# S5 preparation by power rows in small GpSimd pieces, and VectorE's running sums in a PSUM bank

## The chip, the cores and the metric

The kernel runs on one core of a Trainium2 chip. The metric is the time of one execution on the device, in microseconds (us). Beside it there is one profiled execution, whose trace names every instruction with its start, its duration and what it waited for. The engines are TensorE (PE in the rows), VectorE (DVE), ScalarE (ACT), GpSimd (POOL) and SyncE (SP), which only issues loads. A queue is the list of transfers that one engine has issued.

## What is computed

A network of three layers in two blocks over 256 rows of width 1024, all in fp32. The first layer mixes by a convolution beside a retention, the second by an S5 state space with a gated output, the third by three attention branches. Each layer has an FFN. Scales, shifts and gates ("modulation") of the first two layers come from a vector `c`.

```python
c_act = jax.nn.silu(c)
for layer in range(2):
    mod = (c_act @ ada_w[layer] + ada_b[layer])[:, None, :]        # 1024 x 6144 a layer
    shift_m, scale_m, gate_m, shift_f, scale_f, gate_f = jnp.split(mod, 6, axis=-1)
    h = rmsnorm(x, norm_g[layer, 0]) * (1 + scale_m) + shift_m
    mix = conv_retention(h) if layer == 0 else s5(h)
    x = x + gate_m * mix
    h = rmsnorm(x, norm_g[layer, 1]) * (1 + scale_f) + shift_f
    x = x + gate_f * (jnp.square(jax.nn.relu(h @ w_fc1[layer])) @ w_fc2[layer])

# conv_retention: a 31-tap convolution over 512 channels beside the heads
a = a_val * jax.nn.sigmoid(a_gate)
a = lax.conv_general_dilated(a, conv_w, feature_group_count=512, padding='SAME')

# s5: per direction and per group of 16 channels a complex diagonal state of 64
dt = jnp.exp(log_step)[..., None]; mag = jnp.exp(lr * dt)
ab_re, ab_im = mag * jnp.cos(li * dt), mag * jnp.sin(li * dt)      # A
den = lr * lr + li * li; nr, ni = ab_re - 1.0, ab_im
f_re, f_im = (nr * lr + ni * li) / den, (ni * lr - nr * li) / den  # B is scaled by f
```

The S5 scan is not run step by step. Its states are handled in blocks of four steps, so that what is needed ahead of it are the products of `b` with the powers of A (the input weights), of `c` with the powers of A (the output weights), the response inside a block (the "lags"), and tables of cosines and sines of A's angle over the 64 blocks. None of that depends on the data `x`; it is computed on the chip while the first layer runs.

## The kernel before

**Jobs.** TensorE works through a list of jobs in an order written out by hand (`job_order`). `av` to `va` are the projections of the first layer, `cv0` and `cv1` the 8 taps of the convolution that TensorE takes, `rot`, `sc`, `ro`, `rr` the retention, `g0` and `g1` its gates, `mu` and `var` the layernorm of the convolution, `wo0` the output projection, `ms1` the mean squares of the norm ahead of the FFN, `f1.0.0` to `f1.0.15` fc1 and `f2.0` fc2 (eight steps b of 2 panels each). Then comes the S5 layer. A job waits for a bank of PSUM to be free (six rotate, `BANKS`; the seventh and eighth take the side jobs) and for its operands.

**Weights.** SyncE loads panels of 2 MB into a ring of three slots. From `f1.0.0` on each panel is split: ACT writes its high part (`split_high`, L919), VectorE its low part (`split_low`, L1432, 2048 elements a time), and TensorE runs three products per tile instead of one (names with `_split`).

**Modulation.** 24 chunks (`ada0` to `ada23`) of 512 columns. For each, VectorE adds up eight slabs of the weight times `c` (`ada_acc`: L1377 begins with a tensor_scalar, L1380 goes on seven times with scalar_tensor_tensor, all into `ada_acc` in SBUF). Then TensorE adds up over the partitions (`one,ada_acc`). Chunk loads from 4 on are issued by ACT. The load of chunk 7 waits in ACT's queue until chunk 5 is summed, and ACT's copies of `va0` and `va1` (L956) stand behind it; `g0` needs the bank they free.

**Convolution.** VectorE takes 23 taps (`DVE_TAPS`), four channel groups of 256 columns: L1486 begins a sum, L1489 goes on 22 times for each, in two halves of 44. It stands between chunk 4 and the rotary steps, and chunk 5 comes behind them.

**S5 preparation.** VectorE makes A, `f` and their like from 64-column scalars (`s5_scalars`, L1331 to L1353). GpSimd squares a rotation seven times (L695 to L702) and builds eight tables by doubling (L715 to L731). Then, for each of eight sets k, it forms the input weights in four steps (`powers` L738 and L741, `total` L746), loads the next set's `s_bc` (L774), and forms the output weights in five steps (L777, L779, and `powers` and `total` again), which go to memory (L794). TensorE turns the input weights of a set round with 64 transposing matmuls (jobs `wtk.0`, `wtk.1`, names `ident,tabw`); ACT copies them out and writes them to memory. Job `klk` (32 matmuls on `prep`) makes the lags of set k; ACT copies them (L988). TensorE waits for GpSimd by `tab_step`. `wt` and `kl` jobs are laid between the others by the tables `WT_AFTER`, `KL_AFTER`, `SIDE_WT` and `SIDE_KL`: `kl4` behind `f1.0.15`, sets 5 to 7 in fc2.

## Time and profile before

| | us |
|---|---|
| median of 3 runs | 1221.7 |
| lowest and highest | 1219.84, 1222.26 |
| span of the profiled execution | 1222.1 |
| TensorE busy in it | 1181.8 (97%) |
| VectorE | 856.5 (70%) |
| ACT | 531.9 (44%) |
| GpSimd | 434.5 (36%) |
| moved by DMA | 258.18 MB, mean 211 GB/s |

The profiled execution is one more run of the same kernel, and its span lies within the times of the others. A row of the timeline gives the start, the time from there to the end of the last instruction in the row, the engine, the line, the operation with its operands, and in brackets how long the engine stood idle ahead of it and what released it. A row of the groups gives the busy time of all instructions of a kind and the mean of one in ns. A row of the windows gives, for a stretch of time, its length, the busy time of each engine with the number of its instructions, the granted clock of TensorE as a share of full speed, and the busy share and the rate of the DMA engines.

### The profile page before, as it was taken

The page shows a single profiled execution, that of the slowest core. Times are in us where ns is not written, and L with a number is a line of the kernel's source. Part 1 is how long each engine was busy: PE and PEld are TensorE (multiplying, and loading weights), DVE is VectorE, ACT ScalarE, POOL GpSimd, SP SyncE. Part 2 cuts the span into 40 slices and gives each one's busy share as a digit, 9 for nine tenths or more (in the row PEclk, how much of TensorE's full clock was granted, in tenths as well). Part 3 has the DMA queues.
Part 4 walks back from the last instruction along what each step waited for, and adds up shares of the span by engine and source line. Part 5 has one row for each costly group of instructions (what it writes and reads, how often), then busy time and mean ns, then how long its engine had stood idle before and what let it go on. Part 6 is the DMA issues. An engine that isn't in the chain of part 4 may idle for free.

```text
span 1222.1 us, 24460 instructions
## 1 busy us (share of the span) xinstructions
PE 1181.8 (97%) x10684; PEld 1113.0 (91%) x10684; DVE 856.5 (70%) x953; ACT 531.9 (44%) x675; POOL 434.5 (36%) x575
## 2 busy tenths in 40 slices
PE   6899999999999987999999999999999999999998
PEld 5786788999899977999999999898889999999998
DVE  5699898877679489847896343758885566666633
ACT  2130243543234254436454333466488535444331
POOL 7999689999989526400000001000000031000000
PEclk9899999999999999999999999999999999999999
DMA  9982777988887565374655455444333454545541
GB/s 346 395 329 104 243 257 263 360 301 324 324 313 269 213 234 194 119 256 152 233 181 188 159 205 181 160 143 145 132 136 129 151 182 164 195 154 203 190 159 66
DMA packets 112122, 258.18 MB, mean 211 GB/s; under 512 B 5120, under 2 KB 8848, under 8 KB 111888
## 3 DMA queue, kind: packets, MB, share of 16 engines
q1 hardware_dynamic: 83056, 196.18, 45.1%
q10 hardware_dynamic: 25504, 46.81, 10.8%
q0 software_dynamic: 3456, 13.63, 2.9%
q8 instruction: 84, 1.38, 0.5%
q14 instruction: 22, 0.18, 0.0%
HBM read 241.93 MB, written 14.68 MB: 210 GB/s over the span
## 4 chain that ended last, share of the span: by engine, by line
PE 69%; POOL 15%; issue 2%; DVE 1%; ACT 0%; DMA 0%; DVEq 0%; POOLq 0%
PE bank L1987 69%; POOL tabw L741 6%; POOL tabw L738 3%; POOL prep L746 3%; POOL tabw L746 1%; POOL tabw L777 1%; POOL tabw L779 0%; DMA prep<-in_s_bc 0%; POOL tabw L758 0%; PE bank L2560 0%; POOL s_wout L794 0%; DVE h_in L1408 0%; POOL memory_kv L774 0%; ACT prep L1076 0%; ACT ada_slot_split L919 0%
## 5 line engine op out<-in xcount | busy, mean ns | idle before, releaser
L1987 PE MATMUL bank<-squares_split,ring_split 128*128 128x256 f32 x1056 | 299.4, 284 | 0.0
L1987 PEld LDWEIGHTS bank<-squares_split,ring_split 128*128 128x128 f32 x1056 | 203.4, 193 | 0.0
L1380 DVE SCALAR_TENSOR_TENSOR ada_acc<-ada_slot,cact,ada_acc 128x512 f32<-128x512 f32 x150 | 134.8, 899 | 5.1
L1987 PE MATMUL bank<-ada_slot_split,ring_split 128*128 128x256 f32 x432 | 122.3, 283 | 0.0
L1432 DVE TENSOR_TENSOR ring_split<-ring,ada_slot_split 128x2048 fp32r<-128x2048 f32 (+1 forms) x31 | 70.1, 2264 | 55.8 <-ACT ada_slot_split L919 55.8
L1987 PE MATMUL bank<-big_split,ring_split 128*128 128x256 f32 x352 | 99.5, 283 | 0.0
L831 POOL TENSOR_TENSOR y_cat<-y_cat,tmp 128x512 f32<-128x512 f32 x8 | 10.7, 1339 | 235.8 <-DVE tmp L1891 235.8
L817 POOL TENSOR_TENSOR squares<-squares 128x512 f32<-128x512 f32 x4 | 5.5, 1384 | 240.7 <-ACT squares L1137 194.5
L1987 PE MATMUL bank<-big_split,ada_slot_split 128*128 128x256 f32 x296 | 84.9, 287 | 0.0
L1987 PEld LDWEIGHTS bank<-ada_slot_split,ring_split 128*128 128x128 f32 x432 | 82.9, 192 | 0.0
L1432 DVE TENSOR_TENSOR ring_split<-ring,tabw_split 128x2048 fp32r<-128x2048 f32 x22 | 50.4, 2291 | 41.3 <-ACT tabw_split L919 41.3
L1987 PE MATMUL bank<-h_in,ring 128*128 128x256 f32 x320 | 73.7, 393 | 4.4 <-ACT big L956 2.8
L919 ACT ACTIVATE ada_slot_split<-ring 128x2048 fp32r<-128x2048 f32 (+1 forms) x31 | 58.2, 1883 | 45.0 <-PE bank L1987 29.0
L1987 PEld LDWEIGHTS bank<-h_in,ring 128*128 128x128 f32 x320 | 63.1, 198 | 14.0 <-issue 4.9
L1987 PE MATMUL bank<-big_split,tabw_split 128*128 128x256 f32 (+1 forms) x264 | 74.7, 283 | 0.0
L1987 PE MATMUL bank<-h_in_split,ada_slot_split 128*128 128x256 f32 x256 | 72.5, 283 | 0.0
L1432 DVE TENSOR_TENSOR ring_split<-ring,y_cat_split 128x2048 fp32r<-128x2048 f32 x21 | 52.1, 2483 | 28.4 <-ACT y_cat_split L919 28.4
L1432 DVE TENSOR_TENSOR ring_split<-ring,tmp_split 128x2048 fp32r<-128x2048 f32 x20 | 48.3, 2417 | 27.8 <-ACT tmp_split L919 27.8
L1987 PEld LDWEIGHTS bank<-big_split,ring_split 128*128 128x128 f32 x352 | 67.4, 192 | 0.0
L1987 PE MATMUL bank<-squares_split,tmp_split 128*128 128x256 f32 x208 | 60.4, 290 | 2.7 <-DVE h_in_split L1424 2.7
L1987 PE MATMUL bank<-squares_split,y_cat_split 128*128 128x256 f32 x208 | 59.5, 286 | 0.0
L1987 PE MATMUL bank<-squares_split,tabw_split 128*128 128x256 f32 x208 | 59.1, 284 | 0.0
(440 smaller groups left out, 3865.6 us busy)
## 6 DMA issues: line engine op xcount, KB each, us to landing
ring<-in_w_fc SPq DMA_DIRECT2D x32, 2048.0 KB, 8.8
ada_slot<-in_ada_w ACTq DMA_DIRECT2D x20, 2048.0 KB, 11.3
ring<-in_w_in SPq DMA_DIRECT2D x18, 2048.0 KB, 8.3
ring<-in_w_ffn_gate SPq DMA_DIRECT2D x5, 2048.0 KB, 7.9
ring<-in_w_ffn_up SPq DMA_DIRECT2D x5, 2048.0 KB, 7.8
ring<-in_w_ffn_down SPq DMA_DIRECT2D x5, 2048.0 KB, 7.9
ring<-in_w_out SPq DMA_DIRECT2D x4, 2048.0 KB, 8.2
ring<-in_w_branch SPq DMA_DIRECT2D x3, 2048.0 KB, 8.0
```

The source lines that it names most:

```text
L738: step(pool.tensor_tensor(part.rearrange("p (d m c) -> p d m c", d=2, m=8), before, real[:, n_].rearrange("p (d q) r -> p d (q r)", d=2).u ...
L741: step(pool.tensor_tensor(both[:, 128 * d:128 * d + 128].rearrange("p (q r c) -> p q r c", q=4, r=2), one_way(view, steps, e - 1, d)[:, :, ...
L746: step(pool.tensor_tensor(by_step(view, n, steps, e), x_parts[:, 0:256].rearrange("p (d m c) -> p d m c", d=2, m=8), x_parts[:, 256:512].r ...
L777: step(pool.tensor_tensor(x_parts[:, 0:256].rearrange("p (n r c) -> p n r c", n=8, r=2), c_in[k % 2], f_re[:, n_].unsqueeze(3).broadcast_t ...
L817: pool.tensor_tensor(squares_[:, 0:2, :], squares_[:, 0:2, :], squares_[:, 2 * c:2 * c + 2, :], ALU.add).then_inc(s("summed"), 1)
L831: pool.tensor_tensor(merged, merged, tmp3[:, 2 * p:2 * p + 2, :], ALU.add).then_inc(s("summed"), 1)
L919: act.activation(high, whole, ACT.Copy).then_inc(s("w_high"), 1)
L1380: stt(acc, w[:, slab, :], cact[:, slab:slab + 1], acc, ALU.mult, ALU.add)\
L1432: tt(low, whole, high.bitcast(F32), ALU.subtract).then_inc(s("w_low"), 1)
L1987: return pe.matmul(*args, skip_group_check=True, **kw)
```

## The change

1. **Powers of A.** GpSimd computes A to A⁴ itself in 17 short steps (`POWER_STEPS`), and lays them out in `by_row`. A new job `axt` behind `ada1` transposes these (four transposes of 128 x 128). ACT copies the result and writes it to memory (`s_power_rows`). GpSimd reads it back for each set so that a row of powers stands in every partition that needs it. With a second new load for each set, the `b` weights in the turned layout (`s5_b`, 512 KB, made with the other input arrays), the input weights come out of GpSimd in the layout that `wt` made: the `wt` jobs, ACT's copies of them and their writes are gone, and GpSimd writes them itself. `s_bc` shrinks from 512 to 384 KB.
2. **Pieces.** A set is 48 GpSimd instructions: 24 of 128 elements (X, the input weights), 24 of 160 (C, the output weights), instead of 32, most of 128 to 256. Waits between them come by groups. C of set k still waits for the job `kl` of set k − 1.
3. **Tables by sines.** VectorE makes the angles of all tables (`s5_angles`, 16 operations, in place of `s5_scalars`), ACT their sines and cosines behind the sigmoid of `ag0` (sets 0 and 1 of four) and the copy of `q0` (sets 2 and 3), and writes them out. GpSimd's squarings and doublings are gone. The scalars `f` and `den` are made by GpSimd (27 steps, up to `SCALAR_STEPS`) and by four links of VectorE.
4. **Running sums in PSUM.** The seventh bank, until now that of the `kl` jobs and of chunks 0 and 2, is `partial`: VectorE's sums of the chunks from 4 on and of the convolution taps run there, and only the last operation of each writes to SBUF.
5. **Order.** `kl0` goes ahead of `var`, `kl1` behind `ada7`, `kl2`, `kl3`, `kl4` behind `f1.0.1`, `f1.0.6`, `f1.0.12`, `kl5` and `kl6` behind steps 0 and 3 of fc2 (`kl0` to `kl4` share the eighth bank with the chunks now). The identity matrix is the third load on SyncE's queue instead of a late one; `s5_scal` has 64 columns more.

```diff
-WT_AFTER = {4: 2, 9: 3, 13: 4}
-KL_AFTER = {2: 1, 7: 2, 11: 3, 15: 4}
+KL_AFTER = {1: 2, 6: 3, 12: 4}
-SIDE_WT = {1: 5, 3: 6, 5: 7}
-SIDE_KL = {2: 5, 4: 6}
+SIDE_KL = {0: 5, 3: 6}
...
+        partial = bank[BANKS]
...
+            load_rows()
+            pool.dma_start(tabw[:, 1024:2048], a["s5_b"][0]).then_inc(s("rows_in"), 16)
             pool.dma_start(bc[0], a["s5_bc"][0]).then_inc(s("bc_in0"), 16)
             for k in range(8):
-                if k:
-                    job_wait(pool, f"wt{k - 1}.1")
...
-                for e in range(1, 4):
-                    pool.wait_ge(s("tab_step"), done)
-                    powers(x_pow, 128, 4, e, k, a_re, a_im)
-                    done += 3
-                    pool.wait_ge(s("tab_step"), done)
-                    total(x_pow, 128, 4, e)
-                    done += 1
+                pool.wait_ge(s("rows_in"), 32 * (k + 1))
+                settled()
+                for n in range(8):
+                    step(tt(x_part[:, n], x_b[:, n, ::-1, :], x_pow[:, n, 1:2, :].broadcast_to([P, 2, 64]), ALU.mult))
+                settled()
+                for n in range(8):
+                    step(tt(x_b[:, n], x_b[:, n], x_pow[:, n, 0:1, :].broadcast_to([P, 2, 64]), ALU.mult))
+                settled()
+                for r, op in ((0, ALU.subtract), (1, ALU.add)):
+                    for n in range(0, 8, 2):
+                        step(tt(x_b[:, n:n + 2, r, :], x_b[:, n:n + 2, r, :], x_part[:, n:n + 2, r, :], op))
                 if k:
                     job_wait(pool, f"kl{k - 1}")
                     pool.wait_ge(s("wout_out"), 16 * k)
+                settled()
+                pool.dma_start(win_d[k], tabw[:, 1024:2048]).then_inc(s("win_out"), 16)
                 if k < 7:
+                    k_next[0] = k + 1
+                    load_rows()
                     pool.dma_start(bc[(k + 1) % 2], a["s5_bc"][k + 1]).then_inc(s(f"bc_in{(k + 1) % 2}"), 16)
...
+                for n in halves:
+                    step(tt(out_re[:, n], c_re[:, n], by_re[:, n], ALU.mult))
...
+                for n in halves:
+                    step(tt(c_part[:, n], c_im[:, n], by_re[:, n], ALU.mult))
+                if k < 7:
+                    pool.wait_ge(s("win_out"), 16 * (k + 1))
+                    pool.dma_start(tabw[:, 1024:2048], a["s5_b"][k + 1]).then_inc(s("rows_in"), 16)
+                settled()
+                for n in halves:
+                    step(tt(out_im[:, n], out_im[:, n], c_part[:, n], ALU.subtract))
...
+                if n == 0:
+                    job_wait(act, "axt")
+                    act.activation(rowed, ps("axt")[:, :].rearrange("p (j g s) -> p j g s", j=4, g=2), ACT.Copy).then_inc(s("s5a"), 1)
...
                 act.activation(a_sig[:, 2 * j:2 * j + 2, :], ps2(f"ag{j}"), ACT.Sigmoid).then_inc(s("agsig"), 1)
+                if j == 0:
+                    for i in range(4):
+                        table_sines(i)
+                    for i in range(2):
+                        table_cosines(i)
...
+                for i, (v, k, n) in enumerate(TABLE_SETS):
+                    both = v.rearrange("p (k c f) -> p k c f", k=n, c=2)
+                    angle, spare = both[:, :, 0], both[:, :, 1]
+                    tt(angle.rearrange("p k (n t) -> p k n t", n=8),
+                       turn4[:, 8 * k:8 * k + 8 * n].rearrange("p (k n) -> p k n", k=n).unsqueeze(3).broadcast_to([P, n, 8, 64]),
+                       steps64.unsqueeze(1).unsqueeze(1).broadcast_to([P, n, 8, 64]), ALU.mult).then_inc(s("angle"), 1)
+                    dve.wait_ge(s("angle"), 4 * i + 1)
+                    ts(spare, angle, ROUND, None, ALU.add).then_inc(s("angle"), 1)
...
+                run = accb[:, 512 * (k % 2):512 * (k % 2) + 512] if k < EARLY_ADA else partial[:, :]
...
-                        ts(acc, w[:, slab, :], cact[:, slab:slab + 1], None, ALU.mult).then_inc(s("ada_part"), 1)
+                        if k > EARLY_ADA:
+                            dve.wait_ge(s("ada_acc"), k)
+                        ts(run, w[:, slab, :], cact[:, slab:slab + 1], None, ALU.mult).then_inc(s("ada_part"), 1)
                     else:
                         dve.wait_ge(s("ada_part"), links + i)
-                        stt(acc, w[:, slab, :], cact[:, slab:slab + 1], acc, ALU.mult, ALU.add)\
+                        stt(run if i < n - 1 else acc, w[:, slab, :], cact[:, slab:slab + 1], run, ALU.mult, ALU.add)\
...
-                            stt(conv[:, i, :], src, w, conv[:, i, :], ALU.mult, ALU.add).then_inc(s("conv"), 1)
+                            stt(run if tap < DVE_TAPS - 1 else conv[:, i, :], src, w, run, ALU.mult, ALU.add).then_inc(s("conv"), 1)
```

TensorE's row between `rr1` and the first split matmul of `f1.0.0`. `squares,inv` is `var` (x4) and `ms1` (x8), `y_cat,ring` the output projection, `prep` or `prep,early` a `kl` job, `ident,tabw` a `wt` job. Before:

```order
L1987 MATMUL bank<-h_in,ring 128x256 x16
L1987 MATMUL bank<-squares,inv 128x256 x4
L1987 MATMUL bank<-y_cat,ring 128x256 x32
L1987 MATMUL bank<-one,ada_acc 128x1 x4
L1987 MATMUL bank<-ident,tabw 64x64 x32
L1987 MATMUL bank<-y_cat,ring 128x256 x16
L1987 MATMUL bank<-one,ada_acc 128x1 x4
L1987 MATMUL bank<-y_cat,ring 128x256 x16
L1987 MATMUL bank<-prep 32x64 x16
L1987 MATMUL bank<-one,ada_acc 128x1 x4
L1987 MATMUL bank<-squares,inv 128x256 x8
L1987 MATMUL bank<-ident,tabw 64x64 x32
```

Now:

```order
L2026 MATMUL bank<-h_in,ring 128x256 x16
L2026 MATMUL bank<-prep 32x64 x16
L2026 MATMUL bank<-squares,inv 128x256 x4
L2026 MATMUL bank<-y_cat,ring 128x256 x32
L2026 MATMUL bank<-one,ada_acc 128x1 x4
L2026 MATMUL bank<-prep,early 32x64 x16
L2026 MATMUL bank<-y_cat,ring 128x256 x16
L2026 MATMUL bank<-one,ada_acc 128x1 x4
L2026 MATMUL bank<-y_cat,ring 128x256 x16
L2026 MATMUL bank<-one,ada_acc 128x1 x4
L2026 MATMUL bank<-squares,inv 128x256 x8
```

Two `kl` jobs stand here instead of one, earlier, and both `wt` jobs are gone. (The order counts a matmul once where the trace has it as two instructions.)

VectorE's row from the end of the scalars through the convolution's first half. `ada_acc` is a chunk's sum, `big` the convolution's input and sum. Before:

```order
L1353 TENSOR_SCALAR early<-prep 128x64
L1377 TENSOR_SCALAR ada_acc<-ada_slot,cact 128x512
L1380 SCALAR_TENSOR_TENSOR ada_acc<-ada_slot,cact,ada_acc 128x512 x7
L1476 TENSOR_TENSOR big<-bank,big 128x2x256
L1486 TENSOR_SCALAR big<-big,cols 128x256 x2
L1489 SCALAR_TENSOR_TENSOR big<-big,cols 128x256 x44
```

Now, with the last of the four groups of angles in front:

```order
L1379 TENSOR_TENSOR squares<-prep 128x2x512
L1383 TENSOR_SCALAR squares<-squares 128x2x512
L1385 TENSOR_SCALAR squares<-squares 128x2x512
L1387 TENSOR_TENSOR squares<-squares 128x2x512
L1413 TENSOR_SCALAR bank<-ada_slot,cact 128x512
L1416 SCALAR_TENSOR_TENSOR bank<-ada_slot,cact,bank 128x512 x6
L1416 SCALAR_TENSOR_TENSOR ada_acc<-ada_slot,cact,bank 128x512
L1512 TENSOR_TENSOR big<-bank,big 128x2x256
L1524 TENSOR_SCALAR bank<-big,cols 128x256 x2
L1527 SCALAR_TENSOR_TENSOR bank<-big,cols,bank 128x256 x42
L1527 SCALAR_TENSOR_TENSOR big<-big,cols,bank 128x256 x2
```

The order is the same; the running sum has moved from `ada_acc` and `big` to `bank`, and 16 operations on angles stand where 23 small ones stood.

GpSimd's row for set 0, the new one alone (`tabw` holds the powers, `b` and a part sum, `prep` the output weights):

```order
L766 TENSOR_TENSOR tabw<-tabw 128x128 x8
L769 TENSOR_TENSOR tabw<-tabw 128x128 x8
L773 TENSOR_TENSOR tabw<-tabw 128x2x64 x8
L778 DMA s_win<-tabw 128x1024
L754 DMA tabw<-s_power_rows 128x1x1024
L782 DMA early<-in_s_bc 128x768
L790 TENSOR_TENSOR prep<-prep,early 128x2x80 x4
L792 TENSOR_TENSOR prep<-prep,early 128x2x80 x4
L794 TENSOR_TENSOR tabw<-prep,early 128x160 x4
L797 TENSOR_TENSOR prep<-prep,tabw 128x2x80 x4
L800 TENSOR_TENSOR tabw<-prep,early 128x160 x4
L803 DMA tabw<-in_s_b 128x1024
```

Behind these come four more pieces (L806) and the write of the output weights; all eight sets run like this, where each had seven rounds of powers and totals, every round waiting for the one before.

## Rows read from the trace of the kernel before

**Rows 1.** The page's first part: busy time, share, instructions of each engine

```profile
PE 1181.8 (97%) x10684; PEld 1113.0 (91%) x10684; DVE 856.5 (70%) x953; ACT 531.9 (44%) x675; POOL 434.5 (36%) x575
```

**Rows 2.** Windows: window, length, busy PE, PEld, DVE, ACT, POOL; clock, DMA, GB/s

```profile
600.00:800.00 200.00, 200.00 (x1536) 190.12 (x1535) 118.83 (x116) 84.19 (x85) 5.15 (x4) 1.00 0.52 185
```

**Rows 3.** Waits of TensorE: line waited for, us in total, times, longest

```profile
PE bank L1987 <- ACT big L956: 2.8, 1, 2.8
PE bank L1987 <- DVE h_in_split L1424: 2.7, 1, 2.7
PE bank L1987 <- POOL prep L746: 2.1, 1, 2.1
PE bank L1987 <- DVE ada_acc L1380: 1.6, 1, 1.6
...
PE bank L1987 <- POOL tabw L746: 0.4, 1, 0.4
```

**Rows 4.** Windows: the stretch behind TensorE's wait at 129.6

```profile
132.80:136.20 3.40, 3.40 (x9) 2.70 (x8) 3.29 (x6) 0.00 (x0) 3.24 (x6) 0.50 1.06 415
```

**Rows 5.** Timeline of TensorE at `g0`, `wt0`, the first split matmul, and `kl7`

```profile
132.31 8.83 PE L1987 MATMUL bank<-h_in,ring 128*128 128x256 f32 x32 [2.76 <-ACT big L956]
...
172.98 2.08 PE L1987 MATMUL bank<-ident,tabw 64*64 64x64 f32 x64
175.00 7.17 PE L1987 MATMUL bank<-y_cat,ring 128*128 128x256 f32 x32
...
199.78 0.35 PE L1987 MATMUL bank<-squares_split,tmp_split 128*128 128x256 f32 x1 [2.67 <-DVE h_in_split L1424]
...
415.70 0.65 PE L1987 MATMUL bank<-prep,memory_kv 128*32 128x64 f32 x32
```

**Rows 6.** Timeline of ACT: its copies of `va0` and `va1`

```profile
131.56 1.09 ACT L956 ACTIVATE big<-bank 128x512 f32<-128x512 f32 x2 [28.92 <-DVE ada_acc L1380]
```

**Rows 7.** Timeline of VectorE: norm 0, chunk 4, chunk 5

```profile
35.63 3.22 DVE L1411 SCALAR_TENSOR_TENSOR h_in<-x_res,gs,bank 128x256 f32<-128x256 f32 x8
...
54.55 0.48 DVE L1377 TENSOR_SCALAR ada_acc<-ada_slot,cact 128x512 f32<-128x512 f32 x1 [7.90 <-DMA ada_slot<-in_ada_w]
...
124.20 6.91 DVE L1380 SCALAR_TENSOR_TENSOR ada_acc<-ada_slot,cact,ada_acc 128x512 f32<-128x512 f32 x7
```

**Rows 8.** Windows of one line of VectorE alone: L1489, then L1432

```profile
60.00:122.00 62.00, 49.93 (x88) 1.00 0.60 220
...
210.00:400.00 190.00, 59.09 (x23) 0.99 0.87 315
```

**Rows 9.** Groups by line of VectorE and of GpSimd

```profile
L1411 DVE SCALAR_TENSOR_TENSOR h_in<-x_res,gs,bank 128x256 f32<-128x256 f32 x16 | 6.8, 475 | 0.1
L1588 DVE TENSOR_TENSOR big_split<-big,squares_split 128x1024 fp32r<-128x1024 f32 x4 | 6.8, 1696 | 0.0
...
L1411 DVE SCALAR_TENSOR_TENSOR h_in<-x_res,gs,rstd 128x256 f32<-128x256 f32 x8 | 3.7, 477 | 0.0
...
L741 POOL TENSOR_TENSOR tabw<-prep,early 128x128 f32<-128x128 f32 x64 | 50.9, 815 | 0.0
```

**Rows 10.** Timeline: GpSimd in a quiet stretch and beside a split of VectorE

```profile
192.28 0.76 POOL L741 TENSOR_TENSOR tabw<-tabw,early 128x128 f32<-128x128 f32 x2
...
196.50 0.62 POOL L738 TENSOR_TENSOR tabw<-prep,early 128x256 f32<-128x256 f32 x1
...
218.37 2.29 DVE L1432 TENSOR_TENSOR ring_split<-ring,big_split 128x2048 fp32r<-128x2048 f32 x1 [0.60 <-ACT big_split L919]
...
218.45 2.69 POOL L738 TENSOR_TENSOR tabw<-tabw,early 128x256 f32<-128x256 f32 x1
```

**Rows 11.** Windows: a stretch of the first FFN

```profile
210.00:240.00 30.00, 30.00 (x326) 29.57 (x324) 27.64 (x23) 16.24 (x19) 29.12 (x27) 1.00 1.01 353
```

**Rows 12.** GpSimd's DMA issues as a group; issues from 190 to 420 us to landing

```profile
L774 POOL DMA_DIRECT2D prep<-in_s_bc x3 | 1.8, 603 | 0.0
...
prep<-in_s_bc POOLq DMA_DIRECT2D x3, 512.0 KB, 6.1
```

440 lines of the change are left out of this document (220 added, 220 removed), and 4 rows, old and new, of the table jobs.

## The prediction

> **What bounds the kernel now.** Read the busy times first. TensorE works 97% of the span; no other engine reaches 71% [rows 1]. The stretch from 600 to 800 us shows what this means: TensorE is busy all of 200.00 us, at full clock [rows 2]. Work on other engines is then worth only what TensorE waits for, and TensorE's own instructions are worth their full time. So the second view is the list of what TensorE waited for. Four of its lines belong to places that the change touches: 2.8 us for ACT's copy `big` (L956), 2.7 for VectorE's `h_in_split` (L1424), 2.1 for GpSimd's `prep` (L746) and 0.4 for its `tabw` (L746) [rows 3]. The third view is the granted clock behind such waits. Behind the three longer ones (at 132.3, 199.8 and 308.9 us) it is 0.50 for about 3.4 us, with TensorE busy throughout; the first of the three is shown [rows 4]. 0.50 is the lower of the two levels (1.2 instead of 2.4 GHz), so each such stretch does 1.7 us of full-speed work and costs another 1.7 us. Behind GpSimd's wait of 0.4 us I count no such cost.
>
> The prices are then: 2.8 + 1.7 at `g0`, 2.7 + 1.7 before the first FFN job, 2.1 + 1.7 at `kl4`, 0.4 at `wt7`, and the time of the `wt` jobs themselves: 64 matmuls `bank<-ident,tabw` a set, 2.08 us [rows 5].
>
> **The start: +0.7.** `s5_scal` grows by 32 KB, and the identity matrix (64 KB) now comes before the first chunks. Full DMA engines move 353 GB/s [rows 11], so 96 KB cost 0.3 us. The four transposes of `axt` stand between `ada1` and `ada2`. They have 128 columns each, at most 0.5 us in all, and TensorE waits there for VectorE's sums today (1.6 us in its list) [rows 3]. I count them at nothing; without that cover they cost 0.5. ACT's copy of them stands ahead of the first norm's root, on which TensorE's first projections hang. Two 512-element copies of ACT take 1.09 us [rows 6], one 0.55, and I take 0.4 of it for the path.
>
> **`g0`: −4.5.** TensorE's `g0` needs ACT's copies of `va`. ACT stood 28.92 us in its queue behind the load of chunk 7, which waits until VectorE has summed chunk 5 [rows 6]. So VectorE decides, and its row has to be added up from 38.8 us on. Removed: 23 scalar steps up to 46.65, and then 7.90 us without work until chunk 4 had landed [rows 7]. Added: `s5_angles`, which goes over 4096 elements twice with a TENSOR_TENSOR and twice with a TENSOR_SCALAR. A TENSOR_TENSOR of 2048 takes 2.29 [rows 10], so 8192 take 9.2. A TENSOR_SCALAR of 512 takes 0.48 [rows 7], so 8192 take at most 7.7. Four small links take about 1. Together 17.9, and chunk 4 begins at 56.7 instead of 54.55: +2.1. Half of the added work fills time in which VectorE stood.
>
> The convolution's 88 links take 49.93 us now [rows 8], 0.57 each, beside a GpSimd that works all the time. What is one worth with its running sum in PSUM? The nearest row is L1411: the same operation on the same 256 elements, one operand in `bank`, 8 of them in 3.22 us, 0.40 each [rows 7]. 88 × 0.40 = 35.4: −14.5. The links that begin a sum may each lose up to 0.2 us: +1.0 for four of the convolution and one of the chunk. In all −11.4: chunk 5 is summed at 119.7 instead of 131.1 (124.20 + 6.91 [rows 7]). From there ACT needs some 1.5 us to free `g0`, and TensorE arrives at 132.31 − 2.76 = 129.6 [rows 5]. So 8 us of the 11.4 may fail before it waits. The wait and the slow clock behind it go; next in line is TensorE's own row. ACT gets 16 steps of sines, squares and dumps behind `ag0` and `q0`; ACT is busy 44% of the span [rows 1] and had those 28.92 us free behind them, so they cost nothing.
>
> The Trainium skill would price the links otherwise ("VectorE: DVE Perf Modes", section "The TRN2 errata"): fixed costs of 58 cycles from SBUF and 120 from PSUM, at its 0.96 GHz 65 ns more for a link, 5.7 us for 88. Here the trace does not agree: L1411 takes 475 ns with `bank` as an operand and 477 with `rstd` in its place [rows 9]. By the page the gain at this place would be 5.7 us smaller and would still do.
>
> **`wt` and `kl` jobs: −14.6.** All `wt` jobs go: 8 × 2.08 = 16.7. That of set 1, though, stands just in front of the 2.67 us wait for the norm [rows 5]. The norm is VectorE's and ACT's work and is not there sooner, so that wait grows to 4.8 and nothing is saved: −14.6. The 1.7 of slow clock behind it stays. The `kl` jobs (0.65 us each [rows 5]) only move: one more ahead of the norm, one fewer in the FFN.
>
> **GpSimd's waits: −4.2, if it is in time.** `kl4` then gives back 2.1 + 1.7 and `wt7` 0.4. What is a set now? 24 X pieces of 128 elements: two such took 0.76 in a quiet stretch, so 24 × 0.38 = 9.1. 24 C pieces of 160: between 0.38 for 128 and 0.62 for 256 [rows 10] lies 0.44, so 10.6. Five DMA issues at 0.60 [rows 12]: 3.0. Settling between dependent groups: 0.8. Together 23.5 us undisturbed. But while VectorE makes the low part of a weight, GpSimd stands: the 256-element piece that takes 0.62 in quiet took 2.69 from 218.45, beside the 2.29 us split of 218.37 [rows 10]. These splits fill 59.09 of the 190 us from 210 to 400 [rows 8], and L1588 8 to 10 more (6.8 of it shown [rows 9]): 36%. 23.5 / 0.64 = 36.7. Each set also waits 2 to 3 us for its `s_b` rows, which are asked for four pieces before the end of the C part and land after about 6.1 us [rows 12]. That makes 39 us a set, 48 × 0.67 + 7.
>
> A C part can't begin before the `kl` job of the set before. `kl1` is due where `wt0` stood: 172.98 − 4.5 + 0.7 + 0.65 for `kl0` = 169.8. `kl0` stands 64 `y_cat` matmuls (14.3), `ada7` and `var` (1.9) ahead of `wt0`'s place, so C(1) begins at 172.98 − 16.2 − 4.5 + 0.7, about 153 [rows 5], and is ready 10.6 + 1.8 us and some blocking later, at 167.5 to 170.5. I add 0.5 for it. Set 2 is one set without splits, 170 + 3 + 23.5: at about 197. Five further sets at 39 are ready at 392. `kl7` is due at 415.70 + 0.65 − 22.1 = 394 [rows 5]. That is close: 39.4 us a set allowed, 39 needed.
>
> **The sum** is made against the profiled span of 1222.1, 0.4 above the median of the three runs: +0.7 − 4.5 − 14.6 − 4.2 + 0.5 = −22.1, hence **1200.0**. From 510 us on TensorE's work is unchanged. Bounds of what the rows don't show: the copy and the transposes 0 to +1.0, `kl1` 0 to +1.5, the norm's wait 1.5 either way; and one or two `kl` jobs may be a microsecond late. This case: 1196 to 1203, chance 0.48.
>
> **Rivals.** *GpSimd is somewhat late.* At 0.69 to 0.75 us a piece a set takes 40 to 43 us, and `kl7` comes 3 to 18 us late. For it: the margin is 0.4 us a set, and one slow transfer uses it up. Against it: a VectorE sum no longer reads two operands from SBUF, and what stops GpSimd in the rows is an operation that does. 1203 to 1218, chance 0.26. The Trainium skill ("SBUF — State Buffer", section "Who interferes with whom") says that VectorE with two SBUF inputs contends with a GpSimd instruction that reads SBUF, and with one input it doesn't; the piece of 2.69 us agrees with the first half.
>
> *The DMA engines bind in the FFN.* The rows (512 KB) and `s_b` (512 KB) less 128 KB of `s_bc` are 0.9 MB more a set. From 210 to 240 the engines are full, 353 GB/s [rows 11]; over 210 to 400 they move 315 [rows 8]. So there is room for 38 × 190 = 7.2 MB against 5 sets' 4.5 MB, but not at every place: the first 2.9 MB, up to 330 us, are 8 us of full engines, and what finds no room delays panels. 1206 to 1210, chance 0.07.
>
> *VectorE is still late at `g0`.* If a link in PSUM stays at 0.57, chunk 5 is summed 2.1 + 1.0 us later than today; TensorE waits 5.9 us, and the slow clock stays: 1200 + 5.9 + 1.7 = 1207.6 (1205 to 1208), chance 0.07.
>
> *Slower.* Small pieces cost as much as today's 128-element pieces: L741 has a mean of 815 ns [rows 9]. Then a set is 48 × 0.815 + 7 = 46 us, five sets end at 427, 33 us behind 394: 1233. It decides where 24 us are lost, at 44.2 us a set, 0.78 a piece. For it: that mean is measured, in the same buffers, and a short piece can be stopped like a long one. Against it: much of that mean is VectorE's two-operand links beside it, which the change takes away. Chance 0.08.
>
> *Nothing comes of it.* A GpSimd late by 19 to 24 us gives back just what the `wt` jobs and waits saved: within 0.2%, chance 0.04.
>
> **How the numbers follow.** A measurement of this kernel can tell 0.2% from no change, 2.4 us. Faster is below 1219.3: 0.48 + 0.26 + 0.07 + 0.07 = 0.88; same 0.04; slower 0.08. The range 1196 to 1213 holds the first case, the DMA and `g0` cases and two thirds of the late GpSimd: 0.48 + 0.14 + 0.18 = 0.80.
>
> **What would show it.** The convolution's links under 38 us in all, and `g0` behind `sc3` without a gap. No stretch at clock 0.50 near 130, still one near 196. No wait of TensorE for GpSimd between 200 and 400 us, the pieces at 0.6 to 0.67 in mean, `kl7` near 394. The forecast is wrong if pieces average above 0.7 us, if TensorE's list of waits names GpSimd with more than 3 us, or if TensorE waits for `ring` in the FFN.

## The result and the profile after

The changed kernel takes 1214.6 us in the median of 7 runs; the kernel before, run beside it, 1222.0. The ratio is 0.9937, with a 95% interval of 0.9913 to 0.9961: 7.7 us faster, where 22 were forecast, and 1.6 us above the range. The profiled execution spans 1214.6 us. (That the span equals the median is chance: as a run it took 1216.5 us, since the time of a run is 1.9 us more than its span, and the runs of this kernel lie between 1207.5 and 1225.6. What it shows wait by wait is one execution, a little slower than the median.) Experiments are compared by such ratios to the kernel before on the same chip, since that kernel's own median moved between 1219.7 and 1222.3.

(One correction to the description ahead of the prediction: `kl0` to `kl4` stand in the six rotating banks in both kernels. Only `kl5` to `kl7` had the seventh; they now stand in a rotating one that is free in fc2.)

The page's first part, to be read beside [rows 1]:

```profile
PE 1171.8 (96%) x10176; PEld 1103.5 (91%) x10176; DVE 829.9 (68%) x954; ACT 543.2 (45%) x678; POOL 335.7 (28%) x524
```

TensorE has 508 instructions fewer, GpSimd 99 us of work less. What TensorE waited for (line, releaser, us in total, times, longest), beside [rows 3]:

```profile
PE bank L2026 <- DVE mod L1421: 6.5, 3, 4.2
PE bank L2026 <- DVE h_in_split L1460: 4.6, 1, 4.6
...
PE bank L2026 <- DVE ring_split L1468: 1.0, 1, 1.0
PE bank L2026 <- DVE big L1567: 0.9, 1, 0.9
PE bank L2026 <- POOL prep L806: 0.8, 1, 0.8
```

The waits for ACT at `g0` and for GpSimd at `kl4` and `wt7` are gone or small, and the norm's has grown, all as forecast. New is the first line. It names `mod`, VectorE's last small step for a chunk. From chunk 3 on all chunks share the eighth bank, so the matmuls of a chunk can begin only when `mod` of the chunk before has read it, and that `mod` stands in VectorE's row behind the sum of the next chunk and behind splits of weights. Where this is, TensorE's timeline shows:

```profile
130.37 7.07 PE L2026 MATMUL bank<-h_in,ring 128*128 128x256 f32 x32
...
187.91 1.07 PE L2026 MATMUL bank<-one,ada_acc 128*128 128x1 f32 x8 [1.36 <-DVE mod L1421]
...
369.59 1.05 PE L2026 MATMUL bank<-one,ada_acc 128*128 128x1 f32 x8 [0.99 <-DVE mod L1421]
386.48 1.61 PE L2026 MATMUL bank<-one,ada_acc 128*128 128x1 f32 x8 [4.16 <-DVE mod L1421]
...
407.87 0.65 PE L2026 MATMUL bank<-prep,early 128*32 128x64 f32 x32
```

`g0` begins at 130.4 without a wait (132.3 after one of 2.76 in [rows 5]), but `kl7` stands at 407.9, not at 394. The waits are at `ada9`, `ada19` and `ada20`. Behind the first and the last the clock falls to its lower level; windows of both (length; busy PE, PEld, DVE, ACT, POOL; clock; DMA share; GB/s):

```profile
386.80:393.60 6.80, 6.80 (x33) 6.80 (x33) 6.62 (x8) 0.00 (x0) 6.64 (x11) 0.50 0.02 5
188.80:192.20 3.40, 3.40 (x10) 2.77 (x10) 2.31 (x5) 1.32 (x2) 3.40 (x6) 0.50 1.03 361
```

So this execution lost 1.4 + 1.7 at `ada9`, 4.2 + 3.4 at `ada20`, 1.0 at `ada19`, 1.0 at a split, 0.8 at `kl4` and 0.9 at `var`: 14.4 us, and the forecast was 14.6 too low.

VectorE's own row at chunks 9 and 17 names what it waited for:

```profile
180.72 0.75 DVE L1413 TENSOR_SCALAR bank<-ada_slot,cact 128x512 f32<-128x512 f32 x1 [5.37 <-DMA ada_slot<-in_ada_w]
...
329.15 0.75 DVE L1413 TENSOR_SCALAR bank<-ada_slot,cact 128x512 f32<-128x512 f32 x1 [7.47 <-DMA ada_slot<-in_ada_w]
```

At `ada9` the cause is the chunk: its load came late, and `mod` of chunk 8 stands behind its sum. At `ada20` it is not the chunk itself. Its sum was ready at 379.3, before TensorE came at 382.3; late was `mod` of chunk 19:

```profile
378.53 0.75 DVE L1416 SCALAR_TENSOR_TENSOR ada_acc<-ada_slot,cact,bank 128x512 f32<-128x512 f32 x1
379.20 4.69 DVE L1628 TENSOR_TENSOR big_split<-big,squares_split 128x1024 fp32r<-128x1024 f32 x1
383.81 2.54 DVE L1468 TENSOR_TENSOR ring_split<-ring,tmp_split 128x2048 fp32r<-128x2048 f32 x1
386.27 0.15 DVE L1421 TENSOR_TENSOR mod<-bank,cols 128x4 f32<-128x4 f32 x1
...
378.19 1.71 POOL L790 TENSOR_TENSOR prep<-early 128x160 f32<-128x160 f32 x4
379.86 1.69 POOL L792 TENSOR_TENSOR prep<-early 128x160 f32<-128x160 f32 x4
```

The first split takes 4.69 us, where the other five of its kind take 1.22 to 1.57, and beside it GpSimd runs one small piece behind the other. By an estimate from these rows, 1.5 us for that split would have taken 3.2 off the wait of 4.16. So two things meet: late chunks (7.47 us of waiting at chunk 17, more at 19) have left VectorE's row no slack, and one split is held up beside GpSimd's pieces.

The chunk loads came late. The DMA engines from 240 to 360 us, first in the kernel before, then in the changed one (same columns):

```profile
240.00:360.00 120.00, 117.93 (x1114) 113.02 (x1114) 85.41 (x79) 44.00 (x47) 110.88 (x125) 0.99 0.87 312
```

```profile
240.00:360.00 120.00, 119.22 (x1000) 115.18 (x1000) 76.83 (x79) 44.26 (x42) 94.46 (x164) 1.00 1.02 361
```

They are full: share 1.02 instead of 0.87. The issues of the changed kernel from 200 to 400 us with their size and median us to landing:

```profile
ring<-in_w_fc SPq DMA_DIRECT2D x13, 2048.0 KB, 14.8
ada_slot<-in_ada_w ACTq DMA_DIRECT2D x11, 2048.0 KB, 19.0
...
tabw<-s_power_rows POOLq DMA_DIRECT2D x4, 512.0 KB, 13.2
tabw<-in_s_b POOLq DMA_DIRECT2D x4, 512.0 KB, 8.8
```

In the same stretch of the kernel before a chunk took 11.1 us. Note already here that two loads of 512 KB each, on one queue, take 13.2 and 8.8.

### The profile page after: what moved, and what is told of

The parts are those of the page before. It is cut to its first block, busy times and chain, and to the rows that moved or that the text cites. A ratio compares the mean times of both kernels' runs of the same rounds, so it can differ in the third digit from the quotient of the medians.

```text
span 1214.6 us, 23372 instructions
## 1 busy us (share of the span) xinstructions
PE 1171.8 (96%) x10176; PEld 1103.5 (91%) x10176; DVE 829.9 (68%) x954; ACT 543.2 (45%) x678; POOL 335.7 (28%) x524
## 3 DMA queue, kind: packets, MB, share of 16 engines
q10 hardware_dynamic: 25328, 47.07, 11.2%
## 4 chain that ended last, share of the span: by engine, by line
PE 81%; DMA 9%; DVE 6%; issue 2%; SPq 2%; ACT 1%; POOL 0%; DVEq 0%; ACTq 0%
PE bank L2026 80%; DMA ada_slot<-in_ada_w 7%; DVE bank L1416 2%; DMA ring<-in_w_in 1%; DVE ring_split L1468 1%; SPq L595 1%; DVE rstd L1426 1%; SPq L596 1%; DVE ada_acc L1416 0%; DVE bank L1413 0%; PE bank L2589 0%; SPq L635 0%; ACT L892 0%; DVE h_in L1444 0%; DVE big L1589 0%
## 5 line engine op out<-in xcount | busy, mean ns | idle before, releaser
L1416 DVE SCALAR_TENSOR_TENSOR bank<-ada_slot,cact,bank 128x512 f32<-128x512 f32 x120 | 90.6, 755 | 3.9
L1468 DVE TENSOR_TENSOR ring_split<-ring,y_cat_split 128x2048 fp32r<-128x2048 f32 x21 | 49.5, 2357 | 32.5 <-ACT y_cat_split L964 32.5
L964 ACT ACTIVATE tmp_split<-ring 128x2048 fp32r<-128x2048 f32 x20 | 38.2, 1909 | 51.9 <-PE bank L2026 35.9
L964 ACT ACTIVATE y_cat_split<-ring 128x2048 fp32r<-128x2048 f32 x21 | 40.1, 1909 | 47.3 <-PE bank L2026 32.9
```

The lines of the kernel that those rows point to most:

```text
L964: act.activation(high, whole, ACT.Copy).then_inc(s("w_high"), 1)
L1416: stt(run if i < n - 1 else acc, w[:, slab, :], cact[:, slab:slab + 1], run, ALU.mult, ALU.add)\
L1468: tt(low, whole, high.bitcast(F32), ALU.subtract).then_inc(s("w_low"), 1)
```

## Experiments

**Theory A**: the added loads fill the DMA engines, chunks land late, VectorE sums late, TensorE waits. **Theory B**: GpSimd's small pieces hold VectorE's row back. Every expectation stands as written before its run.

### The loads taken away (small_loads)

```diff
-pool.dma_start(tabw[:, 0:1024], bass.AP(pw_d.tensor, 1024 * k_next[0], [[8192, 8], [0, 16], [1, 1024]]))
+w_ = 64 if k_next[0] else 1024
+pool.dma_start(tabw[:, 0:w_], bass.AP(pw_d.tensor, 1024 * k_next[0], [[8192, 8], [0, 16], [1, w_]]))
...
-pool.dma_start(tabw[:, 1024:2048], a["s5_b"][k + 1])
+pool.dma_start(tabw[:, 1024:1088], a["s5_b"][k + 1][:, 0:64])
```

> The changed kernel, but for sets 1 to 7 the power rows and the b rows are loaded in 64 of their 1024 columns only (32 KB instead of 512 KB each; the S5 input weights of these sets are then not the reference's). The number of DMA issues, the waits on them and GpSimd's instructions are the same. Theory A (the DMA engines bind: the 0.9 MB more a set make the loads of modulation chunks land late, VectorE sums them late, TensorE waits for the sum and then runs at the slow clock): chunk loads go back from a median of 16.4 us to 11 or 12, no wait of TensorE at ada9, ada19 and ada20, 8 to 11 us faster than the changed kernel, 1203 to 1207. Theory B (GpSimd's many small pieces hold VectorE's row back, bytes don't matter): chunk loads may land sooner but the waits at ada19 and ada20 stay, 1212 or more.

1200.6 us, ratio 0.9827 (0.9799 to 0.9856), 21.1 us faster than before and 13.4 faster than the changed kernel, more than the 8 to 11 expected. The forecast's 22.1 lies inside the interval (17.6 to 24.6 us), and `kl7` begins where the forecast had it, at 394. So the two loads cost nearly the whole gap; some 3.5 us either way are beyond what this comparison can tell.

```profile
394.58 0.65 PE L2027 MATMUL bank<-prep,early 128*32 128x64 f32 x32
```

Its list of waits:

```profile
PE bank L2027 <- DVE h_in_split L1461: 4.7, 1, 4.7
PE bank L2027 <- DVE ada_acc L1417: 1.6, 1, 1.6
...
PE bank L2027 <- DVE big L1568: 0.8, 1, 0.8
```

`mod` and GpSimd are not in it (the 1.6 us are at 33, before the first projections). GpSimd's pieces are all still there, so theory B is out as the only cause. In this profile no split of VectorE takes more than 2.62 us; whether pieces can hold the row up once loads are slow is another question, taken up under the size of the pieces.

### The same bytes added to the kernel before (extra_bytes)

```diff
                     pool.dma_start(bc[(k + 1) % 2], a["s5_bc"][k + 1]).then_inc(s(f"bc_in{(k + 1) % 2}"), 16)
+                    pool.dma_start(extra_d[k], a["s5_bc"][k:k + 2]).then_inc(s("tab_out0"), 16)
```

> The kernel before, with one added DMA a set on GpSimd's queue that copies 1 MB from memory to memory (7 MB in all), which nobody waits for. Theory A: chunk loads land later (median 14 us or more instead of 11.3), TensorE gets waits for VectorE's sums of chunks between 180 and 400 us which the kernel before has not, 4 to 12 us slower than before, 1226 to 1234. Theory B: only the issue costs (0.6 us a set in GpSimd's row, which kl4 waits for): at most 3 us slower, all of it in the wait for GpSimd at kl4.

1224.3, ratio 1.0019 (1.0001 to 1.0037): 2 us, under theory A's 4 and within theory B's 3, though TensorE's wait for GpSimd grew only from 2.5 to 2.9 us. Chunk loads took 12.5 instead of 11.1, and TensorE never waited for a sum. So 7 MB cost 2 us here, yet taking 7 MB away from the changed kernel gave 13. The two differ in target (memory here, SBUF there), in the way they are read and in how much else the stretch holds, so bytes alone don't explain it.

### Part 4 alone, and all but part 4 (psum_only, sbuf_sums)

```diff
-            return bank[BANKS if name.startswith("kl") or name in ("ada0", "ada2") else BANKS + 1]
+            if name in ("kl5", "kl6", "kl7"):
+                return bank[TURN["ms2"] % BANKS]
+            return bank[BANKS if name in ("ada0", "ada2") else BANKS + 1]
...
-stt(acc, w[:, slab, :], cact[:, slab:slab + 1], acc, ALU.mult, ALU.add)
+stt(run if i < n - 1 else acc, w[:, slab, :], cact[:, slab:slab + 1], run, ALU.mult, ALU.add)
...
-stt(conv[:, i, :], src, w, conv[:, i, :], ALU.mult, ALU.add)
+stt(run if tap < DVE_TAPS - 1 else conv[:, i, :], src, w, run, ALU.mult, ALU.add)
```

> The kernel before with part 4 of the change alone: the running sums of chunks from 4 on and of the convolution in a PSUM bank (kl5 to kl7 go to the bank of the wt jobs for that). By the forecast's own terms: the wait at g0 and the slow clock behind it go (4.5 us); GpSimd's pieces get shorter (L741 from 0.82 to 0.6 us), so kl4's wait and its slow clock (3.8) and wt7's 0.4 go too: 1213 to 1217. Rival: VectorE's links are quicker but GpSimd's pieces are not, since the splits of weights are what stops them: only the first term, 1217 to 1219.

1212.8, ratio 0.9930 (0.9908 to 0.9952): 8.6 us faster, as the terms for `g0` and GpSimd's waits say (4.5 + 4.2). GpSimd's pieces, otherwise untouched, against 815 ns in [rows 9]:

```profile
L744 POOL TENSOR_TENSOR tabw<-prep,early 128x128 f32<-128x128 f32 x64 | 34.0, 553 | 0.0
```

In `sbuf_sums` the running sums of the changed kernel go back to `accb` and `conv`.

> The changed kernel with part 4 undone: all running sums in SBUF again, everything else as changed. If part 4 is worth here what it is in the kernel before (9.4 us) and the rest of the change nothing: 1224, the wait at g0 back with its slow clock. If the small pieces need it (theory B's half: a piece beside two-operand sums costs 0.8 us, so that kl jobs come late): GpSimd in TensorE's list of waits with 10 us or more, 1232 or above.

1238.2, ratio 1.0128 (1.0103 to 1.0153). GpSimd's X pieces (L766) go from 641 to 899 ns, and TensorE waits for it:

```profile
PE bank L2026 <- POOL prep L806: 29.4, 5, 13.8
```

This is the forecast's slower rival come true: its X pieces take 0.70 to 0.90 us, and it ends at 1238 where the rival gave 1233. Part 4 is what kept it from coming true, and it is worth 8.6 us alone, 23 within the change.

One half of the expectation failed: `g0` does not wait here, although the sums are in SBUF. The convolution's links are as quick as in PSUM:

```profile
64.14 17.50 DVE L1527 SCALAR_TENSOR_TENSOR big<-big,cols 128x256 f32<-128x256 f32 x44
77.93 0.85 POOL L754 DMA_DIRECT2D tabw<-s_power_rows  x1 [43.28 <-DMA s_tables<-prep]
```

17.50 / 44 = 0.398 us each, with a GpSimd that stands from 35 to 94 us but for three issues. In `psum_only` GpSimd works beside them (17.8 of the 20 us from 60 to 80), and 42 links take 16.54 us. So a link is slow (0.57) where its sum is in SBUF and GpSimd works; either taken away is enough.

The Trainium skill's rule in "SBUF — State Buffer", section "Who interferes with whom" (two SBUF inputs contend with GpSimd's reads, one does not) agrees with the times of GpSimd's pieces in both runs, 553 against 815 ns and 899 against 641.

### Size of the pieces (big_pieces)

```diff
-halves = [slice(n, n + 2) for n in range(0, 8, 2)]
+halves = [slice(n, n + 4) for n in range(0, 8, 4)]
```

and in the same way for X.

> The changed kernel with GpSimd's pieces twice as large: 24 a set of 256 and 320 elements instead of 48 of 128 and 160, same data and loads. If small pieces matter for VectorE (a split waits for the piece before it): splits of VectorE get longer and TensorE waits more, 3 us or more slower than the changed kernel, above 1217. If they only cost GpSimd fixed time: its busy time falls from 28% by 10 us or more, same time within 2.5 us, 1212 to 1217.

1216.9, ratio 0.9956 (0.9934 to 0.9977); the interval overlaps the changed kernel's. GpSimd is busy for 168 of the 250 us from 150 to 400 instead of 206. TensorE waits 6.0 us for `ring_split` in it, against 1.0. A small loss may be there; it is not shown.

The profiles say more of theory B than the time does. A split of 2048 elements takes 2.3 us alone. In the kernel before and the four made from it (`extra_bytes`, `psum_only`, `psum_extra`, `psum_rows`), whose GpSimd instructions are the old ones, none takes over 3.5 between 150 and 400 us. With the 48 small pieces, nine of thirteen profiles have splits of 4 to 7 us, 16 in all:

```profile
216.08 6.95 DVE L1470 TENSOR_TENSOR ring_split<-ring,tmp_split 128x2048 fp32r<-128x2048 f32 x1 [1.45 <-ACT tmp_split L966]
...
216.26 1.70 POOL L792 TENSOR_TENSOR prep<-early 128x160 f32<-128x160 f32 x4
217.93 1.70 POOL L794 TENSOR_TENSOR prep<-early 128x160 f32<-128x160 f32 x4
219.59 3.74 POOL L796 TENSOR_TENSOR tabw<-early 128x160 f32<-128x160 f32 x4
...
223.17 0.36 PE L2028 MATMUL bank<-squares_split,tmp_split 128*128 128x256 f32 x1 [2.98 <-DVE ring_split L1470]
```

This one is from `rows_plain`. All 16 stand at the same place: beside the first twelve C pieces of a set, the three groups of four that the code sends without a wait (`settled()`) between them. They run at 0.42 us each as if alone; the split gets through only with the twelfth or the piece behind it, which then takes 1.43 to 2.50 us instead of 0.45. TensorE's longest wait for VectorE in the FFN, from 205 to 400 us, follows such a split in the changed kernel (4.2 us at `ada20`), `bc_later` (5.0), `rows_twice` (4.5), `rows_plain` (3.0) and `rows_small` (2.1). In `big_pieces` no split takes over 3.6, and yet nothing is gained. So theory B is a part of some waits, read from single executions; what it is worth in the median no run shows, and a kernel with a wait among the twelve pieces was not tried.

### Shifting jobs (ada20_later, kl_early) and the burst (bc_later)

`ada20_later` has `SIDE_ADA = {..., 4: 19, 6: 20}`.

> The changed kernel with one side job of TensorE moved: ada20 one step of fc2 later (behind step 6 of the table instead of 5). No load is changed. Theory A, with the wait at ada20 (4.2 us, and 6.8 us at the slow clock behind it, worth 3.4) as its largest part: that wait goes or shrinks under 1 us, 4 to 7 us faster than the changed kernel, 1208 to 1211. If the lateness of VectorE's row is met at another place instead (the split of the next panel, the norm behind fc2), the gain is under 2 us.

1213.1, ratio 0.9936 (0.9913 to 0.9959): nothing gained. The wait at `ada20` is gone, but there are waits of 4.3 us for `ring_split` in its place, and the norm's is 6.1. The lateness is VectorE's whole row's; move one job and another meets it, as the second half of the expectation says.

`kl_early` moves each `kl` job one place forward (`kl0` behind `va1`, ..., `KL_AFTER = {1: 3, 6: 4, 12: 5}`).

> The changed kernel with every kl job one place earlier, so that GpSimd does not stand from 120 to 153 us waiting for kl0: kl0 behind va1, kl1 behind g1, kl2 behind ada8, kl3 to kl5 behind f1.0.1, f1.0.6, f1.0.12, kl6 and kl7 in steps 0 and 3 of fc2. Theory A: one set's loads (1.5 MB) move out of the full stretch into the empty one at 120 to 150; chunk loads near 165 and 350 land sooner; 3 to 6 us faster than the changed kernel, 1209 to 1212. If GpSimd or a wait for kl jobs is the limit instead: a wait for GpSimd at kl2 or kl5 of over 2 us and no gain.

1212.9, ratio 0.9918 (0.9894 to 0.9942): perhaps 2 us, less than the expected 3 to 6, with a wait of 2.8 for GpSimd at `kl4`. Both halves of the expectation came half true.

`bc_later` issues the load of `s_bc` ahead of the last product of C.

> The changed kernel with the load of s_bc moved from behind the power rows to the last third of the C part, so that GpSimd no longer sends three transfers (1.4 MB) at once. Bytes and rows are the same. If the burst is what delays the chunk loads: 1204 to 1210 and chunk loads in a median of 14 us or less. If not: 1212 to 1217; at worst b lands later behind it and kl jobs come late, up to 1222.

1213.3, ratio 0.9933 (0.9910 to 0.9957), the changed kernel's time; chunk loads took 18.4 us from 200 to 400, against 19.0. The burst isn't it.

### Which of the two loads (rows_small, b_small)

Each is half of `small_loads`' edit.

> The changed kernel, with only the power rows cut for sets 1 to 7 (64 of 1024 columns; the b rows come whole; S5 input weights of these sets are then not the reference's). If it is bytes alone: half of the 14 us of both loads, about 1207. If the power rows are the expensive half (each one row of memory sent to 16 partitions; they land after 12 to 16 us, b rows after 4 to 10): 1201 to 1204. If b rows are: 1211 or more.

1203.4, ratio 0.9845 (0.9820 to 0.9871): 11.2 of `small_loads`' 13.4 us.

> The changed kernel with only the b rows cut for sets 1 to 7 (64 of 1024 columns; the power rows come whole; S5 input weights of these sets are then not the reference's). The same number of bytes is taken away as in rows_small. If the DMA engines mind bytes, and it was these bytes that pushed the total over what they can carry, this gains like rows_small: 1203 to 1205. If the power rows are the expensive load (11 of the 14 us): 1210 to 1213.

1208.5, ratio 0.9894 (0.9872 to 0.9915): 5.3 us, where neither 1203 to 1205 nor 1210 to 1213 was met. (Its profiled execution was its slowest, 1219.6.) The two don't add (11 + 5 is more than 13), perhaps since what the first relief gives the second can't give again; but with equal bytes taken away the power rows give twice as much.

### The pattern by which the rows are read (rows_plain, rows_spread)

```diff
+src = tab_d[1] if k_ else bass.AP(pw_d.tensor, 0, [[8192, 8], [0, 16], [1, 1024]])
-pool.dma_start(tabw[:, 0:1024], bass.AP(pw_d.tensor, 1024 * k_next[0], [[8192, 8], [0, 16], [1, 1024]]))
+pool.dma_start(tabw[:, 0:1024], src)
```

> The changed kernel; for sets 1 to 7 the load of the power rows reads one of the tables instead (512 KB from 128 different rows of memory, into the same place; the S5 input weights of these sets are then not the reference's). Bytes, issues, waits, target and order are those of the changed kernel, and nothing is added. If the 16-fold reading into SBUF is what is dear: as rows_spread, 1203 to 1208, the packets of s_bc behind it back from 367 ns to about 240. If rows_spread gained by something else (the shift of its transfers): 1211 to 1217.

1206.7, ratio 0.9888 (0.9865 to 0.9910), just clear of the changed kernel's interval: 6 us for nothing but other rows of memory. Together with `rows_small` this divides the power rows' price: 11.2 us in all, 6.0 for the way they are read and 5.2 for their bytes, which is what the equal bytes of `b` cost (5.3). Chunk loads took 14.3 instead of 19.0 from 200 to 400 us. In the trace the packets of `s_bc` (6144 bytes), which follow the rows on their queue, took 237 ns in mean, in the changed kernel 367.

`rows_spread` does that with the right values: six DMAs write the rows out, 16 times each, while GpSimd stands behind set 0.

```diff
+if k == 0:
+    for m in range(2, 8):
+        pool.dma_start(rep_d[m], bass.AP(pw_d.tensor, 1024 * m, [[8192, 8], [0, 16], [1, 1024]])).then_inc(s("rep_out"), 16)
```

> The changed kernel; the power rows of sets 2 to 7 are written out once, each row 16 times, to another place in memory (six DMAs from memory to memory behind set 0, at 120 to 150 us, where the DMA engines are little used), and each set then loads its 512 KB from 128 different rows of memory like b. As many bytes in the full stretch as in the changed kernel, 3.1 MB more in all. If reading the same 8 rows 16 times is what makes this load dear: 1202 to 1208, the power rows landing like the b rows after 7 to 9 us. If it is bytes: 1212 to 1218 as the changed kernel.

1205.1, ratio 0.9869 (0.9846 to 0.9893): 16 us faster than the kernel before and 8 faster than the changed one, although 3.1 MB more are moved. The windows from 240 to 360:

```profile
240.00:360.00 120.00, 120.00 (x1008) 116.10 (x1008) 88.06 (x88) 42.54 (x41) 104.58 (x176) 1.00 0.98 369
```

More GB/s than in the changed kernel at a smaller share, and TensorE without a pause.

`spread_early` is `rows_spread` and `kl_early` in one.

> rows_spread and kl_early in one. If both help by themselves: 1199 to 1204. If rows_spread does nothing: as kl_early, 1210 to 1214.

1220.2, ratio 0.9993 (0.9979 to 1.0006): the two together lose, outside both expectations. The copies now stand in front of set 1, whose `kl1` is due at 153; TensorE waits 12.0 us for GpSimd at `kl1`, `kl2` and `kl4`.

### Repetition or outermost count (psum_extra, psum_rows, rows_twice, twice_early)

```diff
-pool.dma_start(extra_d[k, 1], tab_d[1]).then_inc(s("tab_out0"), 16)
+pool.dma_start(extra_d[k, 1], bass.AP(tab_d.tensor, 1024, [[8192, 8], [0, 16], [1, 1024]])).then_inc(s("tab_out0"), 16)
```

> The kernel before with its running sums in PSUM (psum_only), and two added transfers of 512 KB a set from memory to memory on GpSimd's queue, both from 128 different rows of memory (7 MB in all); nobody waits for them. extra_bytes lost 2 us by as many bytes, small_loads gained 14 by taking as many away. If plain bytes are cheap as long as VectorE's row has slack: within 3 us of psum_only, 1212 to 1217. If it is the stretch without slack that made them dear, and psum_only, whose row is quicker, is nearer to that: 1218 or more.

> psum_extra with one thing changed: the second of the two transfers reads 8 rows of 4 KB, each 16 times, as the power rows are read, instead of 128 different rows. Same bytes, same issues, same target. If reading the same rows again is what the DMA engines are slow at: their busy share from 200 to 330 us rises at no more GB/s, chunk loads land later, 3 us or more slower than psum_extra. If the shape doesn't matter: the same as psum_extra within 2 us.

1213.8 and 1214.3, ratios 0.9943 (0.9921 to 0.9965) and 0.9947 (0.9929 to 0.9965): equal, and some 2 us above `psum_only`, within the 3 expected. The patterned transfer took 13.8 us to land instead of 11.5, but nobody was hurt. These kernels have memory as target, and from 240 to 360 their engines are at 0.94, not at 1.02.

`rows_twice` keeps the rows in memory twice and changes the access pattern's outermost count:

```diff
-bass.AP(pw_d.tensor, 1024 * k_next[0], [[8192, 8], [0, 16], [1, 1024]])
+bass.AP(pw_d.tensor, 1024 * k_next[0], [[8192, 16], [0, 8], [1, 1024]])
```

> The changed kernel; ACT writes the power rows to memory twice (256 KB more, one more DMA behind the first root), and each set's load reads 16 rows, each 8 times, instead of 8 rows, each 16 times. Same bytes, same target, same waits. The rows rule out bytes and, by psum_rows, reading the same memory again as such. What is left is the outermost count of the access pattern, 8 instead of 16 or 128. The Trainium skill ("DMA: Bandwidth & Descriptors", in the section on why a DMA increments its semaphore by 16) says that the slowest dimension decides how many of the 16 engines carry a transfer: with 8, only 8 engines. By that rule a load from 16 rows is carried by all: 1203 to 1208, as rows_plain. If it is the repeated reading into SBUF: 8 times instead of 16 times would at best halve the loss, 1209 to 1214.

1210.7, ratio 0.9914 (0.9887 to 0.9941), between the changed kernel and `rows_plain`, and clear of neither. The trace says more than the time. From 115.0 to 117.5 us the changed kernel has the rows, `s_bc` and a panel under way:

```profile
115.00:117.50 2.50, 2.50 (x8) 1.06 (x7) 2.39 (x4) 0.00 (x0) 2.42 (x6) 1.00 0.53 163
```

The engines are busy for half of the time in the mean, at 163 GB/s, while three transfers are unfinished (the panel lands at 117.3, the rows at 119.1, `s_bc` at 119.9). In `rows_twice` the same load lands after 9.1 us instead of 14.5, at 112.7, and with `s_bc` and the panel still under way the engines are full:

```profile
113.00:115.00 2.00, 2.00 (x7) 1.01 (x6) 1.53 (x3) 0.00 (x0) 1.92 (x5) 1.00 1.02 379
```

That agrees with the rule of the Trainium skill that the expectation names: a slowest dimension of 8 puts a transfer on 8 engines, and what else those 8 carry, a panel or a chunk, would end when they end. Which engine carried what, the trace doesn't show, and the panel itself lands no sooner in `rows_twice` (117.7 against 117.3). And the packets of `s_bc` still took 318 ns, between 367 and 237. So the outermost count is a part of the price and the repeated reading seems to be another; how the 6 us divide is open.

> rows_twice and kl_early in one (no copies that hold up set 1, which spread_early had). If the two gains add (8 and 2 us below the changed kernel): 1202 to 1206. If GpSimd's waits at kl2 and kl4, which kl_early has, weigh more once the loads are quick: 1206 to 1212.

1205.8, ratio 0.9871 (0.9842 to 0.9901), lowest run 1199.8. The gains add here: in the profiled execution, which is that lowest run, TensorE is busy for 200.00 us from 200 to 400, and the chunk loads took 12.9 us. Its DMA engines are at 1.00 and 366 GB/s from 240 to 360, so a full stretch alone does not make TensorE wait. It ties with `rows_spread` as the fastest whole kernel of the study; both beat the kernel before and the changed one.

## Why the prediction was wrong, point by point

- **What bounds the kernel**, and the prices of its waits with the slow clock: right. Every gain and loss above is a wait of TensorE, or its own instructions.
- **Start, +0.7**: `ag0` ended 1.0 us later.
- **`g0`, −4.5**: right in size. The reason given, the sum in PSUM, would do alone (`psum_only`), but is not needed here: by `sbuf_sums` the links are as quick in SBUF, since GpSimd now stands beside most of them, until 94 us, which the forecast left out. `s5_angles` took 16.9 us (17.9), the links 34.9 (35.4), from the timeline of VectorE:

```profile
63.84 16.54 DVE L1527 SCALAR_TENSOR_TENSOR bank<-big,cols,bank 128x256 f32<-128x256 f32 x42
```

  16.54 / 42 = 0.394 each, as L1411 promised [rows 7], and without the 65 ns more that the table of the Trainium skill ("VectorE: DVE Perf Modes", section "The TRN2 errata") has. Chunk 5 was summed at 120.3 (119.7). The chain's first links, however, went from 0.48 to 0.75 us for 512 elements (L1413 above), more than the 0.2 allowed.
- **`wt` jobs, −14.6**, and the norm's wait of 4.8: right as far as one can tell (4.6 measured, though 6.0 to 6.1 in the profiles of several experiments; the total of `small_loads` fits).
- **GpSimd's waits, −4.2**: right but for 0.8 at `kl4`. Its pieces took 0.58 us each (0.67), and instead it waited longer for `s_b`, 37.7 us in all:

```profile
L766 POOL TENSOR_TENSOR tabw<-tabw 128x128 f32<-128x128 f32 x64 | 39.0, 641 | 37.7 <-DMA tabw<-in_s_b 37.7
```

- **Left out: `kl0` ahead of `var`.** TensorE reached `var` before VectorE had the retention's last step: 0.9 us.
- **The step that failed is the DMA rival.** The sum holds no term for the added 0.9 MB a set; the rival got 0.07 on the ground of "38 × 190 = 7.2 MB of room against 4.5 MB". The loads cost 13.4 us (`small_loads`). First, the room was taken at 353 GB/s for every byte, whatever its layout; but the way the power rows are read costs 6.0 us with no byte more (`rows_plain`). Second, the sum looked for late panels, which have slack, and not for chunk loads. These stand on VectorE's path in a fixed order with its splits, and once its row is late every side job of TensorE can be the one to wait. Third, the room was read off the kernel before. From 240 to 360 us that kernel moves 312 GB/s; `psum_only`, in which TensorE has no wait there, 325; `small_loads`, which has no `wt` jobs either and adds hardly a byte, 340; the changed kernel 361. More than half of the increase thus comes with TensorE's shorter row and not with the added loads. The row for it stood in the prediction: the DMA share of 1.01 from 210 to 240 [rows 11]. It said that this stretch had no room at all; a rival up to 1217, with more than 0.07, was the reading of it.
- **Also left out**: that GpSimd's pieces can hold a split up. The prediction counts only the other direction (a split stops GpSimd). In the profiled execution about 3 of the 4.2 us at `ada20` went that way, and perhaps the 3.4 of the slow clock behind it.
- **The expected margin of GpSimd** (0.26 for "late") drew the attention to the wrong engine; without part 4 it would have been right.

Still open: why 7 MB of plain loads cost 7.4 us in the changed kernel (`rows_plain` against `small_loads`: 0.9888 and 0.9827) and about 2 in the kernels with `wt` jobs. That the stretch is fuller does not settle it: from 240 to 360 us the share is 0.97 in `rows_plain` and 0.94 in `psum_extra`, but from 200 to 400 it is 0.88 and 0.90. The other candidates, the target (SBUF or memory) and the splits held up beside the small pieces (3.0 us of wait in `rows_plain`), are untested.

## What to carry to other kernels

Work taken off the bounding engine shortens the time in which the same bytes must be moved (here 312 GB/s became 340 before the added loads count): after a forecast of a gain, divide the bytes of the stretch by its new length, and ask of the load with least slack, not of the largest. Count a transfer's cost by how it is laid out as well: a leading dimension of 8 with each row repeated is not the same as 128 rows. Where GpSimd runs beside VectorE, look at both directions: one operand of VectorE's chains in PSUM was worth 23 us in the changed kernel, through GpSimd's times and not through VectorE's, and twelve short GpSimd instructions without a wait between them held splits of VectorE up to 7 us instead of 2.3.
